# Splitting the sum of each up-projection product into row halves of TensorE's array, with VectorE adding two banks

## The diff under test

Ten of the eleven chunks (tiles 2 to 21 of either half) use a new function. Each of the 24 products of a tile becomes two of 64 rows, one on partitions 0-63 and one on 64-127, which go to two banks. VectorE copies the first bank to SBUF, adds the second to it, and scales the sum there. Before, it scaled straight from the one bank. A bank is given back after the addition.

```diff
+            def project_rows(os_, c, j, xh, xl):
+
+                wh, wl = tiles(c, 8)
+                z = slice(128 * j, 128 * j + 128)
+                for k in range(8):
+                    weights(c, k, 8)
+                    for n, (w, x) in enumerate(((wh, xh), (wl, xh), (wh, xl))):
+                        for o, p in zip(os_, (slice(0, 64), slice(64, 128))):
+                            ins = pe.matmul(o[:, :], w[p, k, z], x[p, k, :], start=k + n == 0, stop=k + n == 9)
                 return ins
...
                     for n, part in enumerate(("fg", "fv")):
-                        o = take((part, t), "v_ffn", "s" + part, t)
-                        up(project(o[:, :], UP + c, 2 * n + j, V2H, V2L), "pe_ffn", part, t)
+                        os_ = [take((part, t, r), "v_ffn", "b" + part, t) for r in range(2)]
+                        up(project_rows(os_, UP + c, 2 * n + j, V2H, V2L), "pe_ffn", part, t)
...
-                up(v.tensor_tensor(scaled_up[part], bank(part, t)[:, :], rstd3, ALU.mult), "v_ffn", "s" + part, t)
+                if t < 2:
+                    up(v.tensor_tensor(scaled_up[part], bank(part, t)[:, :], rstd3, ALU.mult), "v_ffn", "s" + part, t)
+                    return
+                up(v.tensor_copy(scaled_up[part], bank(part, t, 0)[:, :]), "v_ffn", "c" + part, t)
+                own_wait("v_ffn")
+                up(v.tensor_tensor(scaled_up[part], bank(part, t, 1)[:, :], scaled_up[part], ALU.add), "v_ffn", "b" + part, t)
+                own_wait("v_ffn")
+                up(v.tensor_tensor(scaled_up[part], scaled_up[part], rstd3, ALU.mult), "v_ffn", "s" + part, t)
```

More of the change, by code:

```diff
@@ L644, in project @@
                     ins = three(o, wh[:, k, z], wl[:, k, z], xh[:, k, :], xl[:, k, :], k == 0, k == nk - 1)
+                return ins
+            def project_rows(os_, c, j, xh, xl):
[6 more added lines that the diff above has]
+                            ins = pe.matmul(o[:, :], w[p, k, z], x[p, k, :], start=k + n == 0, stop=k + n == 9)
                 return ins
```

## What the kernel has to compute

```python
v = rmsnorm(h, g_ffn[i]) @ w_up[i]            # 512 x 1024 @ 1024 x 5632
v = causal_dwconv(v, ffn_conv_w[i], ffn_conv_b[i])   # 3 taps along the tokens
v_gate, v_val = jnp.split(v, 2, axis=-1)
h = h + (jax.nn.gelu(v_gate) * v_val) @ w_down[i]
```

## The kernel as it stood

| What | us |
|---|---|
| time, median of three runs | 2139.8 |
| span of the profiled execution | 2138.3 |
| TensorE busy | 2017.0 (94%) |
| TensorE weight loads busy | 1264.0 (59%) |
| VectorE busy | 917.8 (43%) |
| ScalarE busy | 576.0 (27%) |
| in the stretch from 1650 to 1868.5 us: TensorE / VectorE / ScalarE busy | 218.49 / 142.63 / 87.70 |

### Its profile

How to read it: one execution, slowest core, us unless ns; L and a number is a source line. 1 busy time by engine, 2 the same in 40 slices (tenths; PEclk the granted TensorE clock), 3 DMA queues, 4 the chain that set the end, 5 groups by cost and what they waited for, 6 DMA issues and landing times.

```text
span 2138.3 us, 23757 instructions
## 1 busy us (share of the span) xinstructions
PE 2017.0 (94%) x9886; PEld 1264.0 (59%) x9886; DVE 917.8 (43%) x1489; ACT 576.0 (27%) x899; POOL 58.6 (3%) x107
## 2 busy tenths in 40 slices
PE   7999999899899899998999898999998999999998
PEld 4888777444343334242433333776686888888886
DVE  4666574310111111110101102887887656666545
ACT  5434323100010000000000001438634444334445
POOL 1000000000000000000000000005200000000000
PEclk9999999899999999999999999999999999999999
DMA  9462116699999999999999999141122232323222
GB/s 344 158 232 83 40 41 275 264 382 417 426 429 427 428 428 427 428 427 427 428 427 428 427 427 377 61 118 41 63 95 79 94 114 79 119 79 109 79 96 82
DMA packets 107931, 529.58 MB, mean 248 GB/s; under 512 B 15045, under 2 KB 43825, under 8 KB 82993
## 3 DMA queue, kind: packets, MB, share of 16 engines
q1 hardware_dynamic: 107825, 528.07, 61.9%
HBM read 525.95 MB, written 2.10 MB: 247 GB/s over the span
## 4 chain that ended last, share of the span: by engine, by line
PE 86%; DMA 7%; DVE 4%; issue 2%; ACT 1%; SPq 0%; ACTq 0%; DVEq 0%
PE bank L1033 21%; PE bank L624 14%; PE bank L625 14%; PE bank L626 14%; PE bank L1098 7%; DMA f<-in_w_gate_dram 4%; PE bank L990 3%; PE bank L1007 3%; PE bank L635 2%; DMA f<-in_w_up_dram 1%; DVE f L2482 1%; PE bank L1197 1%; PE bank L1306 1%; DMA f<-in_w_in_dram 1%; PE bank L836 1%
## 5 line engine op out<-in xcount | busy, mean ns | idle before, releaser
L1033 PE MATMUL bank<-f,high 128*64 128x512 f32 x2048 | 474.1, 610 | 45.8 <-issue 24.0
L624 PE MATMUL bank<-r 128*128 128x512 f32 (+1 forms) x984 | 390.1, 396 | 4.2 <-DVE r L2037 2.7
L625 PE MATMUL bank<-r 128*128 128x512 f32 (+1 forms) x984 | 386.2, 393 | 0.0
L626 PE MATMUL bank<-r 128*128 128x512 f32 (+1 forms) x984 | 385.8, 392 | 0.0
L1033 PEld LDWEIGHTS bank<-f,high 128*64 128x64 f32 x2048 | 153.6, 139 | 336.0 <-issue 321.3
L1098 PE MATMUL bank<-f,high 128*64 128x512 f32 x1024 | 225.4, 597 | 10.3 <-issue 10.3
L1456 ACT ACTIVATE high<-bank 128x512 f32<-128x512 f32 (+3 forms) x97 | 53.2, 579 | 640.0 <-PE bank L635 303.9
L2371 DVE SCALAR_TENSOR_TENSOR f<-bank,low,f 128x512 f32<-128x512 f32 x64 | 48.0, 751 | 399.6 <-PE bank L1007 399.2
L624 PEld LDWEIGHTS bank<-r 128*128 128x128 f32 (+1 forms) x984 | 185.0, 188 | 51.4 <-issue 6.0
L405 DVE TENSOR_TENSOR r<-f,r 128x1024 fp32r<-128x1024 f32 (+3 forms) x171 | 193.6, 1185 | 36.4 <-ACT r L399 36.4
L625 PEld LDWEIGHTS bank<-r 128*128 128x128 f32 (+1 forms) x984 | 185.0, 188 | 40.2 <-issue 1.0
(11 more groups left out here) (373 smaller groups left out, 1807.9 us busy)
## 6 DMA issues: line engine op xcount, KB each, us to landing
f<-in_w_up_dram SPq DMA_DIRECT2D x64, 2048.0 KB, 21.6
f<-in_w_down_dram SPq DMA_DIRECT2D x64, 2048.0 KB, 21.1
f<-in_w_gate_dram SPq DMA_DIRECT2D x63, 2048.0 KB, 20.3
f<-in_w_in_dram SPq DMA_DIRECT2D x13, 2048.0 KB, 7.8
f<-in_w_up_dram SPq DMA_DIRECT2D x22, 1024.0 KB, 6.5
high<-in_w_ada_dram SPq DMA_DIRECT2D x32, 512.0 KB, 5.5
f<-in_w_ada_dram SPq DMA_DIRECT2D x4, 2048.0 KB, 15.3
f<-in_w_out_dram SPq DMA_DIRECT2D x4, 2048.0 KB, 7.9
```

Of the source, the lines that this page charges most:

```text
L624: pe.matmul(o, wh, xh, start=first, stop=False)
L625: pe.matmul(o, wl, xh, start=False, stop=False)
L626: return pe.matmul(o, wh, xl, start=False, stop=last)
L1033: ins = pe.matmul(o[64 * e:64 * e + 64, :], xsT[p % 2][:, 2 * k + r, 64 * e:64 * e + 64], ws[e](2048 * r + 512 * fc), start=k == 0 and r = ...
```

## Forecast, written ahead of the run

TensorE was taken to bound the kernel, VectorE following. VectorE's chain per chunk, 17.8 + 5.5 = 23.3 us, exceeds TensorE's need by 1.5 us; ten chunks add about 15 us, giving 2155 us, range 2142 to 2190.

## Measured

The kernel now needs 0.85% more time.

The changed kernel takes 2158.62 us (median of 4 runs, 2156.37 to 2159.47), the kernel before 2139.98 us in the same comparison. The ratio is 1.0085, with a 95% interval of 1.0071 to 1.0100: 18.6 us slower. The forecast was 2155 us, in a range from 2142 to 2190.

What follows compares the result with a forecast made beforehand.

Steps and rivals of the forecast that it cites:

- The halves are free: Up projection on TensorE: a pair of half products passes side by side in 0.22 to 0.24 us, adding -5 to +12 us.
- worst case: Up projection on TensorE: halves of this data type run one after another, 218 us more, 2358 us; no separate chance given.
- the forecast's 5.6 us: Attention scores on TensorE: 5,120 columns one after another would take about 5.6 us at 1.1 ns a column at most.
- VectorE's chain: Up projection, per chunk: 17.8 us unavoidable plus 8 x 0.69 = 5.5 us added gives 23.3 us, 1.5 more than TensorE needs.
- The sum: Ten chunks of the up projection: VectorE's lag of 1.5 us each reaches TensorE, about 15 us in all.
- the first lead: Up projection: VectorE's initial lead over TensorE, to be used up before its lag delays TensorE; no size given.

## Afterwards

### Why the prediction was right

**The main cause.** VectorE's serial chain became longer than TensorE's chunk, and the low part of the next chunk's weights, which VectorE makes in the same queue, comes too late for TensorE: a chunk starts every 23.13 us in place of 21.76. With undivided products and only VectorE's copy and second combination added, the kernel took 2160.25 us against 2140.07 before; with the halves and no additions it took 2139.94 us. So the halves lose nothing, and the additions alone lose as much as the change (20.2 us against its 18.6). Moving only the copy from VectorE to ScalarE gave 2140.06 us.

**The halves are free: right.** The prediction said that two half products would pass side by side for the price of one, 0.22 to 0.24 us, by the attention scores, which use row halves in the kernel before. Measured alone, 1,920 halves took 217.99 us, 0.227 us a pair. Its worst case, halves one after another (218 us more), is ruled out. The scores had not proved it: the forecast's 5.6 us for them one after another was an upper bound, so the measured 2.55 us spoke for an overlap without showing it. The halves are also not a gain. A likely reason is that an undivided product already fills all 128 rows; no run tests that reason. The Trainium skill, "TensorEngine Tiling (Array Packing)", section "Theoretical Speedup", gives row halves up to twice the speed for a small dimension of 64 or less; this product's sum runs over all 128 rows, and its two halves together measured as long as the whole.

**VectorE's chain: right, a little too long.** The step was: 17.8 us per chunk that cannot be avoided, plus eight operations at 0.69 us, 23.3 us. Measured 23.13 us, against 21.76 before. The added operations took 0.72 us each from start to start, where the kernel makes each wait for the one before it (0.61 where it does not, 1806.13 to 1806.74), but a short wait for ScalarE (0.29 us in every chunk) vanished behind them.

**The sum: right in size, wrong in its parts.** "About 10 x 1.5 us, after the first lead is used up" gave 15 us. There was no lead at the first of these chunks: in the kernel before, the first of these splits starts at 1751.53, and TensorE's next chunk at 1752.89, already 0.17 us later than its beat. So the first chunk, where the additions of two tiles stand ahead of the split, paid 2.4 us at once: the next one started 24.36 us after it (1730.88 to 1755.24), before 21.93 us (1730.96 to 1752.89). Rows of the kernel before, TensorE's starts and that split:

```profile
1730.96 0.39 PE L624 MATMUL bank<-r 128*128 128x512 f32 x1
...
1751.53 4.62 DVE L405 TENSOR_TENSOR r<-f,r 128x1024 fp32r<-128x1024 f32 x4
...
1752.89 0.47 PE L624 MATMUL bank<-r 128*128 128x512 f32 x1
...
1948.86 0.39 PE L624 MATMUL bank<-r,r 128*128 128x512 f32 x1
```

Then the second to ninth chunks paid 8 x 1.37 = 11.0 us by the difference of the periods. The last chunk's VectorE chain was 25.5 us long (1938.92 to 1964.46), as the low parts of the down projection's first four data tiles are made in it; that cost 3.8 us against 21.76. Together 17.2 us, which is how much later after the first divided chunk's start the down projection began (235.05 us, before 217.90). The last 1.5 us came within and behind the down projection (190.97 against 189.44); what they are made of was not separated. So ten chunks at the measured excess of 1.37 us give 13.7 us, and the other 4.9 us are things that the forecast left out: 1.1 more in the first chunk, 2.4 more in the last, 1.5 behind them. That its sum came as near as 15 us to 18.6 is in part luck.

**The same balance from VectorE's side.** 38 tiles lie before the down projection's first split, each with 1.42 us more work: 54 us. In the kernel before, VectorE waited 39.7 us for TensorE from 1731 to 1949 us, 8.5 of it ahead of its first tile. The other 31 us took up added work for nothing, 2.9 us of waits for ScalarE did too, and the rest, some 20 us, delayed the split: 19.3 us by the traces (1945.17 to 1964.46).

**A slip of the text.** The forecast took 1650 to 1868.5 us for the ten chunks of the up projection, and the description of the profile before puts them between 1648 and 1866. In the kernel before these run from 1731 to 1948.8 us, and the stretch holds products of the merge before them and of the first chunk, which the change leaves alone, too. The shape and the pace are the same, 0.227 us a product, so the sum was not touched.

### What to carry to other kernels

Look for the engine that feeds the bottleneck, and count its idle time per period of the bottleneck: here VectorE had 3.98 us per 21.76, and 2.9 us of added work were free while 5.7 us cost the excess in every period. Count the waits in its own chain as occupied time to begin with: the two of 1.41 us in every chunk stayed, and only the short one of 0.29 us was filled by the new work. And a row split of a sum over all 128 rows saved nothing here, and added an evacuation that cost the whole loss; whether it pays where array rows stand idle was not measured.

### What was not expected of the hardware

TensorE's granted clock was 0.54 from 1756 to 1758 us, soon after 2.3 us of idleness, and 0.50 from 1966 to 1971 us, after 3.6 us of it; that is near or at 1.2 GHz, where products came every 0.43 us in place of 0.23 (1966.49, 1966.92). Seven idle times of 0.83 to 1.06 us in the same kernel were followed by full clock (1.00 from 1802 to 1940 us and from 1940 to 1962). The Trainium skill, "TensorE: Matmul & The Clock Gate", section "What's actually happening", describes such a gate, which closes without activity; this trace agrees. With products put into the two waits the clock stayed at 1.00 and the kernel still took 2159.42 us against 2158.62, so the lower clock cost no time that could be measured: VectorE set the pace on either side.

An undivided product and a pair of halves both take 0.227 us. The same page of the Trainium skill, section "The mechanism", says that a weight load overlaps running products only where the row group differs (it also names a background weight buffer as a way to load ahead). The trace shows an overlap without a change of row group: in the kernel before, undivided products ran without a gap for 218.5 us, and weight loads were busy for 180.2 of them. Nor did alternating row groups bring an advantage: with the halves and no additions the time changed by a ratio of 1.0000 (0.9990 to 1.0009).
